# A hybrid convolutional decoder layer on eight cores: one queue for the first loads, matmuls that fill TensorE's early waits, and a last row tile in pieces

## Chip, cores and metric

The kernel runs on the 8 cores of one Trainium2 chip. Each core has its own prompt sequence of 2048 rows and 16 of the 128 sample sequences with 8 rows each; the cores don't exchange anything. The time is the device time of the slowest core, in microseconds. A change of 0.2% is about what a measurement of this kernel can tell from none.

## What is computed

The reference, cut to one layer (`x` has 1024 channels, `w_in` 2560 columns, the feed-forward part 2816):

```python
h = rmsnorm(x, norm_mix_g)
a_val, a_gate, b_gate, c_gate, b_in = split(h @ w_in)
u  = a_val * sigmoid(a_gate)                       # group A, 512 channels
ya = beta_a * silu(layernorm_per_head(causal_dwconv31(u) + bias))
yb = beta_b * b_gate * causal_dwconv3(c_gate * b_in)     # group B, 512 channels
x  = x + concat(ya, yb) @ w_out
h  = rmsnorm(x, norm_ffn_g)
gate, val = split(causal_dwconv3(h @ w_up))
x  = x + (silu(gate) * val) @ w_down
y  = rmsnorm(x, norm_final_g)
```

The last rows of each convolution's input are returned as well. Sixteen meta rows stand ahead of the prompt.

## The kernel before

A core has 2176 rows of its own and the meta rows. Stage 1 takes them in six chunks: chunk 0 has 272 columns (a meta tile of 16 rows and two tiles of 128), chunks 1 to 5 have 384 (three tiles of 128; the last tile of chunk 5 is the sample tile). Stage 2 is the up projection over 22 pairs of column blocks, stage 3 the down projection over 17 row tiles of 128 rows, with the final norm.

What a chunk i goes through at the start, with the names of the code: `load_xn(i)` (L541) loads its tiles x(i,0), x(i,1), x(i,2) from memory, 512 KB each (64 KB for the meta tile). `sq1` (L614) lets ScalarE square a tile and sum it, `root` (L619) takes the square root on ScalarE and the reciprocal on VectorE, `hn1` (L626) scales the tile on VectorE, and `T1` (L647) transposes it with eight matmuls on TensorE and copies the result out with ScalarE. `stA(i, c)` (L670), c from 0 to 3, is the projection of group A: 16 matmuls with the weights wA[c] (8 for the gate, 8 for the value), a Tanh on ScalarE and a product on VectorE, which writes `ub`. `stB(i, c)` (L760) is that of group B with wB[c], 24 matmuls. `spread` (L690) copies `ub` with 16 small transfers into U4, from which `conv` (L706) makes the convolution of width 31. Banks 4 to 7 of PSUM go round among the projections (`pj_bank`, L519), so the third projection block waits until the first was read.

The first loads, in before: SyncE issues the three tiles of chunk 0 at once, and those of chunk 1 behind the landing of x(0,1) (L552, L553; they go to buffers xe0 to xe2). ScalarE issues three small parameter loads. GpSimd issues wA[0] behind the landing of x(0,0), and wA[1] to wA[3] and wB[0] to wB[2] behind that of x(0,2) (L561, L577); then, behind the landing of wA[0], the tiles of chunk 2 and wB[3] (L863, L864). The weight loads convert from 4 bytes an element in memory to 2 bytes: wA[c] is 1 MB read and 512 KB written, wB[c] 1.5 MB read and 768 KB written; the profile gives the KB that are written.

The order of instructions on each engine is not the order of the code. `Prog.add` (L75) only records an operation with what it reads and writes and an assumed cost. `schedule` (L116) then plays the program through with these costs: whenever an engine is free it takes, of what is ready by then, the operation with the lowest `pos`, which is its place in the code. The order that comes out is fixed, and each engine runs it in turn, waiting at semaphores where the real time is later than the assumed one:

```python
now = [o for o in avail[e] if ready[id(o)] <= t0]
if now:
    o = min(now, key=lambda o: o.pos)
```

Transfers are assumed to share one server of 320 bytes per ns and to land 2 us later (L64, L65). So a change at one place makes a new plan for the whole kernel.

The code that leads into the chunk loop (L858 to L877) records chunk 0's norm and transposes, the loads of chunk 2, the constants, then stA(0, 0) to stA(0, 3), `halo(0)` and `setup_cb()`, and only after these `sq1(1, t)`, one `root` for the three tiles of chunk 1, and `hn1(1, t)` and `T1(1, t)`.

The end of the kernel (L1301 to L1314): for each row tile TensorE makes two halves of 512 columns, 22 matmuls each. VectorE adds each half to x2; ScalarE squares and sums the whole 1024 columns; square root, reciprocal; one VectorE instruction over 1024 columns multiplies with the root and with the gain gb3; SyncE stores 512 KB.

## Time and profile before

| | |
|---|---|
| median of 3 runs | 807.36 us (806.93 to 808.4) |
| the profiled execution | 805.48 us |
| its span on the slowest core, core 5 | 803.9 us |
| spans of cores 0 to 7 | 801.0, 803.1, 801.3, 802.7, 802.3, 803.9, 802.9, 799.4 us |
| TensorE busy | 770.4 us, 96% of the span, 4994 matmuls |
| VectorE, ScalarE, GpSimd busy | 557.8, 412.4, 211.4 us |
| chain that ended last, by engine | PE 84%, DMA 4%, issue 3%, ACT 3%, DVE 3% |

The page's view in 40 slices of 20 us has this for TensorE, its granted clock and the transfers:

```profile
PE   5799999999999999999999999999999999999995
...
PEclk9899999999999999999999999999999999999998
```

Each digit is a tenth of the slice. TensorE has idle time at both ends, and is busy elsewhere. A busy TensorE is not one at its peak: the ends of matmuls are modelled and overlap the next ones.

### The profile page before, as it was taken

Reading aid. Unit: us, or ns where it says so; the run is one execution under the profiler, and the core shown is the slowest. Engines: PE = TensorE matmul, PEld = TensorE weight load, DVE = VectorE, ACT = ScalarE, POOL = GpSimd, SP = SyncE. Lnnn points to the kernel's source line nnn. Section 1 sums busy time; section 2 is a strip of 40 time slices with the busy share of each in tenths; the row PEclk is TensorE's granted clock in tenths of the full one; section 3 lists DMA queues with packets and bytes.
Section 4 is the critical chain, followed back from the end, with each engine's and each line's share of the span. In section 5 each row is a group of like instructions: output and inputs, shape, how many; then the busy total and the mean of one; then the engine's idle time right before and its main releaser. Section 6 shows DMA issues by size and latency. Waiting matters only on the chain.

```text
span 803.9 us, 15076 instructions; the slowest of 8 cores (799.4 to 803.9 us)
## 1 busy us (share of the span) xinstructions
PE 770.4 (96%) x4994; PEld 400.9 (50%) x4994; DVE 557.8 (69%) x627; ACT 412.4 (51%) x648; POOL 211.4 (26%) x278
## 2 busy tenths in 40 slices
PE   5799999999999999999999999999999999999995
PEld 2566555556565644444445444445444444444442
DVE  4457557867797877789999999999899805333222
ACT  5447487696855576565645555555556303111111
POOL 5003101202141311354444434434444400000000
PEclk9899999999999999999999999999999999999998
DMA  8988955552696773131221311311312453523211
GB/s 202 176 176 156 179 144 147 120 197 62 145 205 177 160 184 135 34 59 32 44 47 31 55 35 30 59 32 34 54 29 38 99 157 124 192 105 113 96 53 53
DMA packets 40179, 83.81 MB, mean 104 GB/s; under 512 B 10115, under 2 KB 22915, under 8 KB 39958
## 3 DMA queue, kind: packets, MB, share of 16 engines
q1 hardware_dynamic: 32756, 55.42, 23.9%
q0 software_dynamic: 7056, 27.27, 20.5%
q8 instruction: 41, 0.67, 0.3%
q14 instruction: 36, 0.29, 0.1%
q10 hardware_dynamic: 290, 0.15, 0.1%
HBM read 80.90 MB, written 19.71 MB: 125 GB/s over the span
## 4 chain that ended last, share of the span: by engine, by line
PE 84%; DMA 4%; issue 3%; ACT 3%; DVE 3%; SPq 2%; POOL 0%; DVEq 0%; ACTq 0%; POOLq 0%
PE ps L1083 35%; PE ps L1291 20%; PE ps L665 14%; PE ps L828 6%; DMA arena<-xp 3%; PE ps L715 3%; ACT arena L499 3%; PE ps L1123 3%; DVE arena L503 2%; SPq L487 2%; PE ps L642 1%; DMA arena<-arena 1%; DVE arena L515 1%; DVE arena L508 1%; PE ps L737 0%
## 5 line engine op out<-in xcount | busy, mean ns | idle before, releaser
L1083 PE MATMUL ps<-arena 128*128 128x512 bf16 x1408 | 308.5, 378 | 0.8 <-ACT arena L499 0.3
L499 ACT ACTIVATE arena<-arena 128x168 f32<-128x168 f32 (+7 forms) x219 | 153.9, 709 | 235.2 <-DVE arena L508 133.8
L503 DVE SCALAR_TENSOR_TENSOR arena<-ps,arena 128x1020 f32<-128x1020 f32 (+2 forms) x200 | 234.5, 1191 | 17.4 <-ACT arena L499 8.9
L1083 PEld LDWEIGHTS ps<-arena 128*128 128x128 bf16 x1408 | 135.0, 97 | 163.3 <-issue 1.6
L503 DVE SCALAR_TENSOR_TENSOR arena<-arena 128x168 f32<-128x168 f32 (+10 forms) x217 | 187.7, 874 | 32.8 <-POOL arena L782 14.3
L665 PE MATMUL ps<-arena 128*128 128x384 bf16 (+1 forms) x960 | 160.2, 325 | 7.9 <-ACT arena L499 6.2
L1291 PE MATMUL ps<-arena 128*128 128x512 bf16 x748 | 161.6, 379 | 0.0
L508 POOL TENSOR_TENSOR arena<-arena 128x1020 bf16<-128x1020 f32 (+2 forms) x88 | 118.1, 1343 | 112.8 <-DVE arena L503 86.8
L499 ACT ACTIVATE arena<-ps,arena 128x1020 f32<-128x1020 f32 (+2 forms) x112 | 109.6, 987 | 51.1 <-PE ps L1083 50.6
L508 DVE TENSOR_TENSOR arena<-ps,arena 128x512 f32<-128x512 f32 (+4 forms) x98 | 60.9, 623 | 103.1 <-PE ps L1291 86.8
L665 PEld LDWEIGHTS ps<-arena 128*128 128x128 bf16 x960 | 93.2, 100 | 66.2 <-issue 12.9
L499 ACT ACTIVATE arena<-ps 128x384 f32<-128x384 f32 (+5 forms) x175 | 83.5, 488 | 65.8 <-PE ps L665 49.7
L1291 PEld LDWEIGHTS ps<-arena 128*128 128x128 bf16 x748 | 73.2, 98 | 88.0
L515 DVE RECIPROCAL arena<-arena 128x1 f32<-128x1 f32 (+3 forms) x55 | 62.8, 1149 | 66.0 <-ACT arena L499 66.0
L828 PE MATMUL ps<-arena 128*128 128x512 bf16 (+1 forms) x288 | 64.8, 379 | 0.0
L499 ACT ACT_TABLE_LOAD x41 | 52.6, 1283 | 21.2 <-DVE arena L503 14.4
L512 POOL COPY arena<-arena 128x64 f32<-128x64 f32 (+3 forms) x80 | 19.2, 241 | 131.5 <-DVE arena L503 88.6
L753 POOL TENSOR_SCALAR arena<-arena 128x384 bf16<-128x384 f32 (+1 forms) x24 | 20.3, 849 | 89.4 <-ACT arena L499 89.1
L828 PEld LDWEIGHTS ps<-arena 128*128 128x128 bf16 (+1 forms) x288 | 27.0, 97 | 32.5 <-issue 1.5
L715 PE MATMUL ps<-arena 128*32 128x384 bf16 (+2 forms) x768 | 30.9, 310 | 2.0 <-DMA arena<-arena 1.8
L642 PE MATMUL ps<-arena 128*128 128x128 bf16 (+2 forms) x288 | 22.2, 224 | 10.4 <-DVE arena L503 7.8
L782 POOL TENSOR_SCALAR arena<-arena 128x384 f32<-128x384 f32 (+2 forms) x24 | 16.8, 700 | 55.4 <-DVE arena L508 55.3
(41 smaller groups left out, 223.0 us busy)
## 6 DMA issues: line engine op xcount, KB each, us to landing
arena<-xp SPq DMA_DIRECT2D x29, 512.0 KB, 6.4
arena<-wup POOLq DMA_DIRECT2D x22, 512.0 KB, 6.5
x2d<-arena SPq DMA_DIRECT2D x17, 512.0 KB, 4.2
arena<-x2d SPq DMA_DIRECT2D x17, 512.0 KB, 5.6
yp<-arena SPq DMA_DIRECT2D x16, 512.0 KB, 2.7
arena<-arena SPq DMA_DIRECT2D x64, 97.8 KB, 3.5
arena<-wdn POOLq DMA_DIRECT2D x11, 512.0 KB, 6.1
arena<-winb POOLq DMA_DIRECT2D x4, 768.0 KB, 26.7
```

What stands on the lines that cost most here:

```text
L499: P.add("act", lambda e: e.activation(out=out, in_=in_, func=func, **kw), reads=reads, writes=writes, c=c - 60.0, table=TABLES.get(func), ...
L503: P.add("dve", lambda e: e.scalar_tensor_tensor(out=out, in0=in0, scalar=scalar, in1=in1, op0=op0, op1=op1), reads=reads, writes=writes, c ...
L508: P.add(eng, lambda e: e.tensor_tensor(out=out, in0=in0, in1=in1, op=op), reads=reads, writes=writes, c=c, name=name)
L515: P.add("dve", lambda e: e.reciprocal(out=ap, in_=ap), reads=keys, writes=keys, c=100.0 + 6.4 * fsz(ap), name="recip")
L642: ins = e.transpose(out=pv[:, k, 0:nt], in_=hn[h][0:nt, 128 * k:128 * k + 128], identity=ident_b[0:nt, 0:nt])
L665: ins = e.matmul(ps[:, b, 0:n], lhsT=wt[:, k, off:off + 128], rhs=hT[p][:, k, 0:n], start=(k == 0), stop=(k == 7))
L715: ins = e.matmul(ps[32 * q:32 * q + 32, b, 0:n], lhsT=L[:, 32 * c + 8 * q + m, :], rhs=U4[:, 4 * c + q, m:m + n], start=(m == 0), stop=(m ...
L753: P.add("pool", lambda e: e.tensor_scalar(out=mixT[i % 2][:, c, 0:n], in0=r, scalar1=prm[:, PBA + c:PBA + c + 1], scalar2=1.0, op0=ALU.mul ...
L828: ins = e.matmul(ps[0:nt, b, 0:512], lhsT=mixT[p][:, k, col:col + nt], rhs=w_out[:, k, 512 * hf:512 * hf + 512], start=(kk == 0), stop=(kk ...
L1083: ins = e.matmul(ps[:, b, :], lhsT=wv[:, k, 128 * gv:128 * gv + 128], rhs=h2T[:, k, c0:c0 + 512], start=(k == 0), stop=(k == 7))
L1123: ins = e.matmul(ps[:, b, 138 * gv:138 * gv + 138], lhsT=wv[:, k, 128 * gv:128 * gv + 128], rhs=h2T[:, k, c0:c0 + 138], start=(k == 0), st ...
L1291: ins = e.matmul(ps[:, b, :], lhsT=actT[:, k, col:col + 128], rhs=wd_slice(k, hf)[0], start=(k == 0), stop=(k == NJ - 1))
```

## The change

Four things. Chunk 1's tiles leave SyncE's queue: GpSimd issues them, behind wA[0] and ahead of wA[1], and all of wA and of wB[0] to wB[2] wait for the landing of x(0,1) now. The squares and the root of chunk 1 are recorded ahead of stA(0, 0), and the first Tanh waits for `st1_2`, which is that root's reciprocal. `keep_warm` adds 28 groups of four matmuls of 128 columns, 112 in all, whose results nobody reads: 10 groups that may run from the time that the identity matrix is there, 18 from the time that stA(0, 0) is through; their `pos` of a million lets the plan take them only where TensorE has nothing else that is ready. And the last row tile is made in three pieces of 512, 256 and 256 columns, each with its own sum of squares; the gain is multiplied in before the root is known, and the two halves are scaled by ScalarE and VectorE and stored through two queues.

```diff
-    load_xn(1, early=True, after=["xn1"])
...
     for c in range(4):
-        dma("pool", wA[c].rearrange("p k n -> p (k n)"), wina[c], writes=[f"wA{c}"], pool="wa", n=4, after=["xn0" if c == 0 else "xn2"])
+        dma("pool", wA[c].rearrange("p k n -> p (k n)"), wina[c], writes=[f"wA{c}"], pool="wa", n=4, after=["xn1"])
+        if c == 0:
+            load_xn(1, eng="pool", early=True, after=["xn1"])
...
     for c in range(3):
-        dma("pool", wB[c].rearrange("p k n -> p (k n)"), winb[c], writes=[f"wB{c}"], pool="wb", n=4, after=["xn2"])
+        dma("pool", wB[c].rearrange("p k n -> p (k n)"), winb[c], writes=[f"wB{c}"], pool="wb", n=4, after=["xn1"])
...
+    def keep_warm(count, after):
+        def f(e):
+            ins = None
+            for m in range(4):
+                ins = e.matmul(ps[:, 0, 128 * m:128 * m + 128], lhsT=ident_b, rhs=ident_b, start=True, stop=True)
+            return ins
+        for _ in range(count):
+            P.add("pe", f, reads=["ident_b"], writes=["ps0"], after=after, c=228.0, name="warm").pos = 10 ** 6
...
-        act(tmp[t][:, 0:n], psb(bg, n), AF.Tanh, [f"ps{bg}"], [f"tmp{t}"], scale=0.5)
+        act(tmp[t][:, 0:n], psb(bg, n), AF.Tanh, [f"ps{bg}"], [f"tmp{t}"], scale=0.5, after=["st1_2"] if (i, c) == (0, 0) else ())
...
-    for c in range(4):
-        stA(0, c)
-    halo(0)
-    setup_cb()
     for t in range(3):
         sq1(1, t)
     root(st1, 0, 3, "st1")
+    keep_warm(10, ["ident_b"])
+    for c in range(4):
+        stA(0, c)
+        if c == 0:
+            keep_warm(18, [f"ps{a_bank[(0, 0)]}"])
+    halo(0)
+    setup_cb()
...
+    def last_tile(n):
+        kind, row = tiles3[n]
+        s = n % NX2
+        col = row + (SEQ if kind == "s" else 0)
+        bq = [banks3[n], banks3[n] + 1, pair_slot()]
+        spans = [(0, 512), (512, 256), (768, 256)]
...
+        for q, (c0, w) in enumerate(spans):
...
+            P.add("pe", f, reads=wk + [f"at{k}" for k in range(NJ)], writes=[f"ps{bq[q]}"], c=NJ * w / 2.37, name=f"D{n}.{q}")
+            xa = x2[s][:, c0:c0 + w]
+            tt("dve", xa, pv, xa, ALU.add, [f"ps{bq[q]}", f"x2_{s}"], [f"xq{q}"])
+            act(hn3[:, c0:c0 + w], xa, AF.Square, [f"xq{q}", "st3"], ["junk3", f"st3_{3 + q}"], accum_out=st3[:, 3 + q:4 + q])
+            if q == 0:
+                P.add("dve", lambda e: e.tensor_scalar(out=st3[:, 6:7], in0=st3[:, 3:4], scalar1=1.0 / D, scalar2=EPS, op0=ALU.mult, op1=ALU.add),
+                      reads=["st3_3"], writes=["st3_6"], c=150.0, name="part")
+            if q == 1:
+                dve_stt(st3[:, 6:7], st3[:, 4:5], 1.0 / D, st3[:, 6:7], ALU.mult, ALU.add, ["st3_4", "st3_6"], ["st3_6"])
+            tt("dve", xa, xa, gb3[:, c0:c0 + w], ALU.mult, [f"xq{q}", "gb3"], [f"xq{q}"])
+        act(st3[:, 5:6], st3[:, 5:6], AF.Sqrt, ["st3_5", "st3_6"], ["st3_5"], scale=1.0 / D, bias=st3[:, 6:7])
+        recip(st3[:, 5:6], ["st3_5"])
+        act(x2[s][:, 0:512], x2[s][:, 0:512], AF.Copy, ["xq0", "st3_5"], ["xq0"], scale=st3[:, 5:6])
+        dma("act", dst[:, 0:512], x2[s][:, 0:512], reads=["xq0"], pool="yl", n=1)
+        P.add("dve", lambda e: e.tensor_scalar(out=x2[s][:, 512:D], in0=x2[s][:, 512:D], scalar1=st3[:, 5:6], scalar2=None, op0=ALU.mult),
+              reads=["xq1", "xq2", "st3_5"], writes=["xq1", "xq2"], c=600.0, name="fin")
+        dma("sp", dst[:, 512:D], x2[s][:, 512:D], reads=["xq1", "xq2"], pool="y", n=4)
```

## Rows read from the trace of the kernel before

**Rows 1.** Stretches of core 5: length, busy us (count) by engine, clock, DMA, GB/s

```profile
6.60:9.05 2.45, 0.00 (x1) 0.03 (x1) 2.11 (x4) 0.86 (x3) 0.57 (x3) 1.00 1.05 152
...
14.84:18.62 3.78, 3.78 (x16) 2.16 (x16) 0.00 (x0) 2.63 (x4) 1.18 (x3) 1.00 0.98 203
...
28.89:34.24 5.35, 5.35 (x40) 4.16 (x41) 3.03 (x4) 1.61 (x3) 0.00 (x0) 0.58 1.05 177
34.24:45.00 10.76, 10.76 (x74) 6.87 (x72) 6.77 (x9) 3.52 (x6) 1.13 (x1) 1.00 1.00 248
```

**Rows 2.** Timeline of core 5: start, length, idle time before and its end

```profile
20.34 3.36 PE L665 MATMUL ps<-arena 128*128 128x272 bf16 x16 [1.72 <-DMA arena<-wina]
24.25 1.06 ACT L499 ACTIVATE arena<-arena 128x1024 bf16<-128x1024 f32 x1 [2.95 <-DMA arena<-xp]
28.89 1.01 PE L642 MATMUL ps<-arena 128*128 128x128 bf16 x8 [5.18 <-DVE arena L503]
```

**Rows 3.** First loads on core 5, by tensor and window: issue and landing

```profile
L487 SPq DMA_DIRECT2D arena<-xp x2: 408/418/429, 1.5 to 2.0; - x2
DMA to landing us min/median/max: 4.3/5.7/7.2
...
L487 POOL DMA_DIRECT2D arena<-wina x4: 535/550/719, 4.4 to 10.8; - x4
...
DMA to landing us min/median/max: 8.8/12.3/16.7
...
L487 SPq DMA_DIRECT2D arena<-xp x1: 728/728/728, 7.1 to 7.1; - x1
DMA to landing us min/median/max: 16.9/16.9/16.9
...
L487 POOL DMA_DIRECT2D arena<-winb x4: 537/562/575, 11.3 to 15.5; - x4
...
DMA to landing us min/median/max: 20.5/26.7/35.8
...
L487 POOL DMA_DIRECT2D arena<-xp x3: 527/530/532, 13.8 to 15.0; - x3
DMA to landing us min/median/max: 28.6/30.0/30.7
```

**Rows 4.** Issues of the whole kernel: KB each, median us to landing

```profile
arena<-wup POOLq DMA_DIRECT2D x22, 512.0 KB, 6.5
```

**Rows 5.** Core 5, then core 7: TensorE from stA(0, 3) on; last chain

```profile
34.24 20.80 PE L665 MATMUL ps<-arena 128*128 128x272 bf16 x152
...
769.90 25.27 PE ps L1291 x117
...
31.39 20.80 PE L665 MATMUL ps<-arena 128*128 128x272 bf16 x152
...
769.94 20.73 PE ps L1291 x96
```

**Rows 6.** End of core 5: timeline of the last tile, landing of its store

```profile
795.33 0.69 DVE L508 TENSOR_TENSOR arena<-ps,arena 128x512 f32<-128x512 f32 x1 [4.13 <-PE ps L1291]
796.11 1.06 ACT L499 ACTIVATE arena<-arena 128x1024 bf16<-128x1024 f32 x1 [7.96 <-DVE arena L508]
797.35 0.29 ACT L499 ACTIVATE arena<-arena 128x1 f32<-128x1 f32 x1
797.75 0.17 DVE L515 RECIPROCAL arena<-arena 128x1 f32<-128x1 f32 x1 [1.73 <-ACT arena L499]
798.02 1.28 DVE L503 SCALAR_TENSOR_TENSOR arena<-arena 128x1024 f32<-128x1024 f32 x1
...
DMA to landing us min/median/max: 2.6/2.6/2.6
```

**Rows 7.** Groups by shape, whole kernel: count, busy us, mean ns

```profile
L508 DVE TENSOR_TENSOR arena<-ps,arena 128x256 f32<-128x256 f32 x4 | 1.7, 419 | 0.0
...
L499 ACT ACTIVATE arena<-ps 128x272 f32<-128x272 f32 x12 | 4.7, 394 | 5.6 <-PE ps L665 5.6
```

More of the change, by code:

```diff
@@ L493, in build, with act @@
     TABLES = {AF.Silu: "silu", AF.Tanh: "silu", AF.Sqrt: "sqrt"}
-    def act(out, in_, func, reads, writes, name="act", **kw):
+    def act(out, in_, func, reads, writes, name="act", after=(), **kw):
         c = 190.0 + 0.833 * fsz(in_)
@@ L498, in act @@
         c += 190.0 if "accum_out" in kw else 0.0
-        P.add("act", lambda e: e.activation(out=out, in_=in_, func=func, **kw), reads=reads, writes=writes,
+        P.add("act", lambda e: e.activation(out=out, in_=in_, func=func, **kw), reads=reads, writes=writes, after=after,
               c=c - 60.0, table=TABLES.get(func), name=name)
@@ L668, in mm8 @@
         return f
+    a_bank = {}
     def stA(i, c):
@@ L1300, in build, with f @@
             down_mm(n, hf, 0, KLEAD)
+    def last_tile(n):
[4 more added lines that the diff above has]
+        spans = [(0, 512), (512, 256), (768, 256)]
+        dst = ys if kind == "s" else yp[row:row + 128, :]
+        for q, (c0, w) in enumerate(spans):
+            pv = ps[:, bq[q], 0:w]
+            def f(e, pv=pv, c0=c0, w=w):
+                ins = None
+                for k in range(NJ):
+                    wt = wd_slice(k, c0 // 512)[0][:, c0 % 512:c0 % 512 + w]
+                    ins = e.matmul(pv, lhsT=actT[:, k, col:col + 128], rhs=wt, start=(k == 0), stop=(k == NJ - 1))
+                return ins
+            wk = sorted({wd_slice(k, 0)[1] for k in range(NJ)})
+            P.add("pe", f, reads=wk + [f"at{k}" for k in range(NJ)], writes=[f"ps{bq[q]}"], c=NJ * w / 2.37, name=f"D{n}.{q}")
[15 more added lines that the diff above has]
+        dma("sp", dst[:, 512:D], x2[s][:, 512:D], reads=["xq1", "xq2"], pool="y", n=4)
@@ L1301, in build @@
     for n, (kind, row) in enumerate(tiles3):
+        if n == len(tiles3) - 1:
+            last_tile(n)
+            break
         s = n % NX2
```

1 line of the change is left out of this document (added).

## The prediction

> **What bounds the kernel now.** I read the stretches of TensorE first, because it is busy for 96% of the span and only its gaps and its slow parts can give time back. Two places stand out: the first 34 us and the last 9. Then I read what ended the waits there, then the landings of the first loads, then core 7 beside core 5, then the last tile.
>
> In the first 34 us TensorE does little, and does it slowly. stA(0, 0) takes 3.78 us for 16 matmuls of 272 columns [rows 1], 236 ns each, 1.15 columns a ns: the 1.2 GHz level, although the granted clock reads 1.00 there. From 34.24 on the rate is 2.4 columns a ns (74 matmuls, 16 of 272 and 58 of 384 columns, 26,600 columns in 10.76 us). In 28.89 to 34.24 the granted clock is 0.58 on average with TensorE busy throughout, and then 1.00 [rows 1]. The waits: stA(0, 1) waits for wA[1] until 20.34; then the transposes of chunk 1 stand ahead of stA(0, 2) in the fixed order, and they wait until 28.89, after 5.18 us of idleness, for hn1, which waits for one root over all three tiles, so for x(1,2): ScalarE takes it up at 24.25 after 2.95 us of waiting for the transfer [rows 2]. So stA(0, 3) begins at 34.24, though wA[3] had landed long before, at 10.8 + 16.7 = 27.5 [rows 3]. From there TensorE runs without a gap for 20.80 us [rows 5].
>
> At the end, after the last matmul at 795.17 (769.90 + 25.27 [rows 5]), comes a serial chain: add, square, root, reciprocal, scale, to 799.30, and a store that lands 2.6 us after its issue [rows 6].
>
> **The front, step by step.** The first load of weights now waits for x(0,1), at 1.5 + 4.3 = 5.8, where it was issued at 4.4 [rows 3]. A load of this size by GpSimd, nearly alone, lands 6.5 us after its issue [rows 4]: wA[0] at 12.4, where it was 4.4 + 8.8 = 13.2. It is needed when chunk 0 is transposed, about 14.3 (14.84 before, and x(0,2), which landed at 2.0 + 7.2 = 9.2 beside these loads, comes a little sooner without them). Next in the queue are the three tiles of chunk 1. The tiles of chunk 2, through the same queue, landed from 42.4 (13.8 + 28.6) to 45.7 (15.0 + 30.7), 1.65 us apart [rows 3]: x(1,2) at 17.4, before at 7.1 + 16.9 = 24.0. Then wA[1] to wA[3], 1 MB read each. Fastest price: wB[0], 1.5 MB, landed at 11.3 + 20.5 = 31.8, 4.3 us behind wA[3], 2.9 us a MB; that gives wA[3] at 26.1. Slower price: between wA[0] at 13.2 and wA[3] at 27.5 both queues moved some 4.5 MB, 3.2 us a MB, and 4.5 MB from 12.4 on give 26.8. I take 26.6, as the first load also has x(0,2) beside it. Bounds for its start of use are 26.1 and 27.5, the second being no earlier landing at all.
>
> With that the order of events is: root of chunk 1 about 19 (17.4, a square of 1.06 and its sum, root 0.29, reciprocal 0.17 [rows 6]), three hn1 of 1.28 each, transposes from 20.5 to 23.5, stA(0, 1) about 20.3, stA(0, 2) at wA[2], about 23.6, stA(0, 3) at 26.7. That is **7.5 us** ahead of 34.24. Chunk 1's transposed tiles are there by 25, needed at 28.6.
>
> Does that gain last? The cores answer it. Core 7 starts stA(0, 3) at 31.39, 2.85 us ahead of core 5; the stretch behind it takes 20.80 us on both; its last matmul ends at 790.67, 4.5 us ahead [rows 5]. So a lead at this point is kept to the end. What could absorb part of 7.5 us is the next loads: moved by 7.5, the stretch ends at 47.5, and wB[3] landed at 15.5 + 35.8 = 51.3 [rows 3]. stB(1, 0) can run first, 24 matmuls of 384 columns, 3.9 us at 2.4 columns a ns, so stB(0, 3) is due at 51.4, just behind the old landing. The tiles of chunk 2 land at 42.4 to 45.7 [rows 3] and are squared on ScalarE inside the stretch, which must empty the banks in the same order; its last third, where I expect them, moves to 40.6 to 47.5. I take off 0.4 for both; the most is 1.5, the last tile's landing against the middle of that third. Front: **7.1 us**, bounds 5.2 (27.5, and 1.5 lost) and 8.1.
>
> The other edits of the front I cost at nothing. GpSimd issues three more transfers, 0.53 us each [rows 3], and holds a memset and selects behind the landing at 5.8; they feed work beyond 34 us, and without that cover they would cost their own 2 us. SyncE loses three issues and has no others before the spread. The first Tanh waits for the reciprocal of chunk 1, about 19; behind it on ScalarE are copies of chunk 1's transposes, and who waits is stA(0, 2), for the bank, at 23.6: 4 us of slack, less a table load. Squaring chunk 1 first saves two table switches of ScalarE, off the path. The first 10 groups fall in gaps like 6.60 to 9.05 [rows 1]; at the slow rate (236 ns for 272 columns, so 111 ns for 128) they take 4.4 us, which can push the first transposes by 2 us, but those of x(0,2) come at 12 and are not touched. The 18 groups are 72 matmuls: 3.9 us at 2.4 GHz, from 16.2 to 20.1, just ahead of wA[1]; at 111 ns they are 8.0 us. The faster clock itself shortens stA(0, 0) to stA(0, 2) by 1.9 us each, but these lie ahead of a landing. Its worth is that stA(0, 3) and what follows start at full rate, which they did at 34.24 already.
>
> The Trainium skill, TensorE: Matmul & The Clock Gate, section Part 1: The HAM clock gate, says that the throttled state is the default and activity releases it. The 236 ns agree with it, the 1.00 in the clock column doesn't; by the column the groups would always cost 3.9 us and the slow rival below had no chance, by the rule it has one, and the sum is the same.
>
> **The end.** TensorE's columns stay the same; more matmuls of 256 columns cost at most 0.1. After the last matmul the new chain is: 0.17 of handover, add of 256 columns 0.42 [rows 7], square of 256 columns and its sum 0.50 (394 ns for 272 columns [rows 7], and the sum, which made 1.16 of 1.06 [rows 6], costs 0.1), root 0.29, reciprocal 0.17, scaling of 512 columns 0.62 (half of 1.06, and a fixed part, the dearer of the two halves), and four handovers of 0.09: 2.53. Before it was 4.13. Saved 1.6. The stores are half as large and go through two queues; the row is 2.6 for 512 KB [rows 6], I take 0.3 off, with 0 and 0.6 as ends. The multiplication with the gain hides beside the square; uncovered it is 0.4. End: **1.8 us**, bounds 1.2 and 2.3.
>
> Sum: 7.1 + 1.8 = 8.9. The profiled execution took 805.48 us (span 803.9 and 1.6 around it) and comes to 796.6; the median of the runs, 807.36, stands 1.9 above it, so I forecast 798.5. 0.2%, or 1.6 us, is what a measurement can tell.
>
> **Rivals.** (1) *Less of the lead.* One queue delivers later than I priced, or the new plan puts a transpose of chunk 1, a copy, or a square of chunk 2 ahead of work that was ready. For it: the plan is remade for the whole kernel, from costs that assume 2 us of latency where the row has 6.5 us for a load that should then take 5.3. Against: core 7. stA(0, 3) at 29 to 32, gain 2.2 to 5.2 and the end: 800.4 to 803.4. Chance 0.25. The Trainium skill, DMA: Bandwidth & Descriptors, section SWDGE vs HWDGE vs iDMA, speaks against moving tiles to GpSimd: its descriptors lie in SBUF and VectorE can lock it out, while SyncE's transfers are immune; no row here shows a longer issue than 0.78 us on either.
>
> (2) *Given back later.* Chunk 1's spread and the loads of w_out meet more transfers, since the queues are full until 51 us; the lead shrinks to 2 or 3 us by 130 us: about 802.5 to 803.5. For it: transfers at a share of 1.00 to 1.05 in rows 1. Against: core 7 gained another 1.65 us behind that point. Chance 0.08.
>
> (3) *The front does not move*, because stA(0, 3) still waits for something at 34; the end alone is left: 807.36 - 1.8 = 805.6. Chance 0.04.
>
> (4) *Slower.* The 18 groups stand in TensorE's fixed order ahead of stA(0, 1), and run at 1.2 GHz. stA(0, 0) from 14.3 to 18.1, the groups until 26.1, stA(0, 1) 3.4 us to 29.5, three transposes of 1.01 [rows 2] to 32.5, stA(0, 2) 3.8 to 36.3, and stA(0, 3) itself slow by 1.9: 4.0 us late, less 1.8 of the end: 809.6. It decides from where the groups end after about 22, so only if the clock has not risen by then. Against: in before it rose within 5.35 us of gapless work [rows 1], and stA(0, 0) with the groups is longer than that. Chance 0.03.
>
> (5) *More*: 26.1 for wA[3], full 2.3 at the end, and a lead that grows as core 7's did: about 795.5. Chance 0.05.
>
> **How the numbers follow.** My forecast, 796.5 to 800.4, has 0.55. The range goes up over rival 1 and most of 2, and down to rival 5: 795.5 to 803.5. Left out are 3, 4 and the tails, under 0.2. Faster by over 0.2%: all but rival 4 and part of 3, 0.93; within 0.2%: 0.04; slower: 0.03.
>
> **What would show it.** wA[0] lands by 12.4, x(1,2) by 17.5, wA[3] by 26.6; stA(0, 3) starts within 0.3 us of wA[3]'s landing; TensorE's matmuls of 272 columns take about 116 ns from stA(0, 0) on; no idle of 5 us; a table load fewer or two; the gapless stretch of 20.80 us starts near 27; last matmul near 788.0, and 2.5 us from it to the last scaling. The prediction is wrong if wA[3] lands before 27 and stA(0, 3) starts after 29 (then the order is to blame), if the stretch starts at 27 and the last matmul comes after 790.5 (given back later), or if the groups end after 22.

## Result and profile after

| | before | after |
|---|---|---|
| median of the runs | 808.4 us (7 runs) | 803.48 us (7 runs, 802.67 to 804.66) |
| ratio to before, 95% interval | | 0.9941, 0.9928 to 0.9955 |
| the profiled execution | 805.48 us | 803.38 us |
| span of the slowest core | 803.9 us (core 5) | 801.8 us (core 4) |
| last matmul ends, mean of 8 cores (latest) | 793.3 (795.1) | 792.2 (794.8) |

The change gives 0.6%, some 4.8 us, where 8.9 were forecast. The direction is right and the size is little over half of the forecast; 803.48 us lies 0.02 us inside the upper edge of the range, just above where rival 1 (less of the lead) ends. The two profiled executions differ by 2.1 us only, because that of before was a quick one, 1.9 us under the median of the first three runs. A difference of one profiled pair is therefore read with care below, and sizes are taken from the ratios. The ratios, and the medians of the kernels below, leave out disturbed runs, in which the cores of a die show a lower granted clock; the 808.4 of this table still holds one, of 954.5 us, and is 807.9 without it.

TensorE in the first 55 us of core 4, the slowest core of the changed kernel (timeline of TensorE: start, length, the line and form, the count, and in brackets the idle time before it and what ended it):

```profile
8.93 3.81 PE L656 MATMUL ps<-arena 128*128 128x128 bf16 x36
12.67 0.91 PE L643 MATMUL ps<-arena 16*128 16x16 bf16 x16
15.38 0.67 PE L643 MATMUL ps<-arena 128*128 128x128 bf16 x8 [1.80 <-DVE arena L503]
...
17.31 3.78 PE L675 MATMUL ps<-arena 128*128 128x272 bf16 x16 [0.94 <-ACT arena L499]
20.89 5.01 PE L656 MATMUL ps<-arena 128*128 128x128 bf16 x72
25.74 0.61 PE L643 MATMUL ps<-arena 128*128 128x128 bf16 x8
26.18 2.02 PE L675 MATMUL ps<-arena 128*128 128x272 bf16 x16
28.04 1.06 PE L643 MATMUL ps<-arena 128*128 128x128 bf16 x16
28.93 2.02 PE L675 MATMUL ps<-arena 128*128 128x272 bf16 x16
31.11 20.89 PE L675 MATMUL ps<-arena 128*128 128x384 bf16 x152 [0.17 <-ACT arena L499]
```

L656 are the idle groups, L643 the transposes, L675 the projections. What the reader is to see, beside [rows 1, 2, 5]: TensorE no longer idles for 5 us; the gapless stretch starts at 31.11 and no longer at 34.24; but stA(0, 0) begins at 17.31 and not at 14.84, behind groups that stand from 8.93 to 12.74, and it is as slow as before. From 26.18 on, stA(0, 1) and stA(0, 2) take 2.02 us each; stA(0, 1) took 3.36 before. And the stretch begins with 384 columns: the new plan puts a block of chunk 1 ahead of stA(0, 3), so it doesn't start with wA[3] any more.

The same core by stretches (as [rows 1]: length, busy time and count of TensorE, its weight loads, VectorE, ScalarE, GpSimd, granted clock, share of the transfer engines, GB/s):

```profile
8.93:12.38 3.45, 3.45 (x34) 3.45 (x34) 3.00 (x5) 1.21 (x3) 3.45 (x7) 1.00 0.50 77
15.38:15.79 0.41, 0.41 (x8) 0.41 (x9) 0.00 (x0) 0.00 (x0) 0.00 (x0) 1.00 0.55 180
17.31:20.89 3.58, 3.58 (x16) 2.31 (x17) 0.00 (x0) 2.02 (x3) 1.57 (x3) 0.50 1.05 303
20.89:22.62 1.73, 1.73 (x18) 1.73 (x17) 0.00 (x0) 1.09 (x3) 0.00 (x0) 0.50 0.96 161
22.62:25.70 3.08, 3.08 (x58) 3.08 (x57) 2.15 (x3) 2.32 (x5) 0.00 (x0) 1.00 1.06 158
```

The 36 matmuls of the first groups (nine of the ten) take 3.81 us, 106 ns each until 12.38, the 1.2 GHz level, whatever the clock column says there (last section). At 12.38 the clock rises, and the transposes of x(0,2), eight matmuls in 0.67 us where the slow rate takes 1.01 [rows 2], still have it. But TensorE has idled for 1.80 us ahead of them, and at 15.79, with the last of them, the clock falls; stA(0, 0) runs at 0.50. It is full again from 22.62, inside the 18 groups, whose matmuls go from 107 ns to 55 ns there. It is the same on all eight cores: up at 11.9 to 14.3 us, down at 15.3 to 17.7, up again at 20.1 to 23.2. So the first ten groups did raise the clock, and it was lost again before the real work came.

The first weights, on cores 4 and 5 of the changed kernel (one tensor's issues: durations in ns, first and last issue in us; then the time from issue to landing, where the least is that of wA[0]); core 4 first:

```profile
L487 POOL DMA_DIRECT2D arena<-wina x4: 565/581/722, 8.0 to 11.4; - x4
...
DMA to landing us min/median/max: 8.1/16.4/21.0
```
```profile
L487 POOL DMA_DIRECT2D arena<-wina x4: 567/585/719, 7.7 to 11.0; - x4
...
DMA to landing us min/median/max: 5.6/13.8/18.5
```

Issue and landing of wA[0] are 8.0 and 16.1 on core 4, 7.7 and 13.3 on core 5; in before they were 4.4 and 13.2 [rows 3]. Over all cores, landings in us (mean and latest):

| | before | after | forecast |
|---|---|---|---|
| x(0,1) | 6.8, 8.5 | 7.0, 8.1 | 5.8 |
| wA[0] | 13.3, 14.6 | 14.3, 16.5 | 12.4 |
| x(1,2) | 23.1, 24.1 | 19.7, 22.0 | 17.4 |
| wA[3] | 27.3, 28.3 | 29.9, 32.4 | 26.6 |
| wB[3] | 51.5, 52.6 | 54.2, 55.8 | not priced |

The end of core 4 (timeline, as [rows 6]; then the last piece of its chain, and the landing of its two stores):

```profile
794.90 0.42 DVE L508 TENSOR_TENSOR arena<-ps,arena 128x256 f32<-128x256 f32 x1 [0.73 <-PE ps L1331]
795.42 0.42 ACT L499 ACTIVATE arena<-arena 128x256 bf16<-128x256 f32 x1 [1.89 <-DVE arena L508]
...
796.02 0.29 ACT L499 ACTIVATE arena<-arena 128x1 f32<-128x1 f32 x1
...
796.41 0.16 DVE L515 RECIPROCAL arena<-arena 128x1 f32<-128x1 f32 x1
796.67 0.72 ACT L499 ACTIVATE arena<-arena 128x512 f32<-128x512 f32 x1 [0.36 <-DVE arena L515]
...
DMA to landing us min/median/max: 2.0/2.3/2.5
```

From the last matmul (794.8) to the end of the last scaling (796.67 + 0.72) it is 2.6 us, where before had 4.13. From the last matmul to the end of the span it is 7.0 us, on the mean of the cores too, and was 8.8.

### The profile page after: what moved, and what is told of

It reads as the page before. It is cut to its first block, busy times and chain, and to the rows that moved or that the text cites. A ratio compares the mean times of both kernels' runs of the same rounds, so it can differ in the third digit from the quotient of the medians.

```text
span 801.8 us, 15311 instructions; the slowest of 8 cores (797.0 to 801.8 us)
## 1 busy us (share of the span) xinstructions
PE 773.3 (96%) x5070; PEld 409.9 (51%) x5128; DVE 558.4 (70%) x633; ACT 414.7 (52%) x653; POOL 213.7 (27%) x281
## 4 chain that ended last, share of the span: by engine, by line
PE 87%; DVE 4%; issue 3%; ACT 2%; SPq 2%; DMA 1%; POOL 0%; DVEq 0%; ACTq 0%; POOLq 0%
PE ps L1099 35%; PE ps L1307 19%; PE ps L675 16%; PE ps L841 6%; PE ps L728 3%; PE ps L1139 2%; SPq L487 2%; ACT arena L499 2%; DVE arena L503 2%; PE ps L1331 1%; PE ps L643 1%; PE ps L656 1%; DVE arena L508 1%; DMA arena<-arena 1%; DVE arena L515 1%
## 5 line engine op out<-in xcount | busy, mean ns | idle before, releaser
L1099 PE MATMUL ps<-arena 128*128 128x512 bf16 x1375 | 304.8, 378 | 2.7 <-DVE arena L503 0.7
L503 DVE SCALAR_TENSOR_TENSOR arena<-ps,arena 128x1020 f32<-128x1020 f32 (+2 forms) x200 | 234.4, 1191 | 17.4 <-ACT arena L499 8.4
L1099 PEld LDWEIGHTS ps<-arena 128*128 128x128 bf16 x1408 | 135.0, 97 | 163.4 <-issue 1.8
L503 DVE SCALAR_TENSOR_TENSOR arena<-arena 128x168 f32<-128x168 f32 (+11 forms) x217 | 186.6, 867 | 39.1 <-POOL arena L795 19.3
L675 PE MATMUL ps<-arena 128*128 128x384 bf16 (+1 forms) x960 | 156.8, 321 | 4.3 <-ACT arena L499 4.2
L1307 PE MATMUL ps<-arena 128*128 128x512 bf16 x689 | 151.2, 379 | 0.8
L675 PEld LDWEIGHTS ps<-arena 128*128 128x128 bf16 x960 | 91.8, 99 | 61.4 <-issue 9.6
L1307 PEld LDWEIGHTS ps<-arena 128*128 128x128 bf16 x704 | 68.9, 98 | 82.8
L499 ACT ACT_TABLE_LOAD x41 | 52.6, 1283 | 19.1 <-DVE arena L503 13.7
L512 POOL COPY arena<-arena 128x64 f32<-128x64 f32 (+3 forms) x80 | 19.4, 243 | 129.2 <-DVE arena L503 83.9
L795 POOL TENSOR_SCALAR arena<-arena 128x384 f32<-128x384 f32 (+2 forms) x24 | 17.5, 728 | 64.6 <-DVE arena L508 64.6
L728 PEld LDWEIGHTS ps<-arena 128*32 128x32 bf16 x768 | 20.7, 98 | 15.2 <-issue 8.2
## 6 DMA issues: line engine op xcount, KB each, us to landing
arena<-xp POOLq DMA_DIRECT2D x6, 512.0 KB, 21.5
```

What stands on the lines that cost most here:

```text
L499: P.add("act", lambda e: e.activation(out=out, in_=in_, func=func, **kw), reads=reads, writes=writes, after=after, c=c - 60.0, table=TABLE ...
L503: P.add("dve", lambda e: e.scalar_tensor_tensor(out=out, in0=in0, scalar=scalar, in1=in1, op0=op0, op1=op1), reads=reads, writes=writes, c ...
L512: P.add(eng, lambda e: e.tensor_copy(out=out, in_=in_), reads=reads, writes=writes, c=c, name=name)
L675: ins = e.matmul(ps[:, b, 0:n], lhsT=wt[:, k, off:off + 128], rhs=hT[p][:, k, 0:n], start=(k == 0), stop=(k == 7))
L728: ins = e.matmul(ps[32 * q:32 * q + 32, b, 0:n], lhsT=L[:, 32 * c + 8 * q + m, :], rhs=U4[:, 4 * c + q, m:m + n], start=(m == 0), stop=(m ...
L795: P.add("pool", lambda e: e.tensor_scalar(out=ac, in0=zb[:, c, 0:fw], scalar1=w[0], scalar2=1.0, op0=ALU.mult, op1=ALU.mult), reads=[f"z{c ...
```

## Experiments

Four theories stood against each other. **W**: the groups stand in the way, ahead of work that is ready. **L**: the load stream starts too late, at the landing of x(0,1). **K**: the groups pay, by the clock. **D**: the plan's new order gives the lead back later. Each session has its own runs of before.

| kernel | median us | ratio, 95% interval | stretch starts | last matmul, mean (latest) |
|---|---|---|---|---|
| session 1: before | 807.28 | | | |
| no groups | 804.24 | 0.9971, 0.9959 to 0.9982 | 30.5 | 791.6 (794.7) |
| without the first 10 groups | 804.57 | 0.9967, 0.9955 to 0.998 | 29.0 | 792.0 (796.7) |
| loads early, no groups | 800.04 | 0.9918, 0.9902 to 0.9934 | 28.7 | 790.8 (792.9) |
| before with the last tile in pieces | 805.27 | 0.9978, 0.9967 to 0.9988 | 32.7 | 793.0 (795.8) |
| session 2: before | 807.48 | | | |
| the changed kernel again | 803.36 | 0.9951, 0.9934 to 0.9968 | 31.0 | 792.1 (795.0) |
| old loads, new order, no groups | 806.42 | 0.9987, 0.9975 to 0.9998 | | 796.1 (798.4) |
| loads early, old order, no groups | 799.83 | 0.9907, 0.9891 to 0.9923 | 28.5 | 790.1 (791.7) |
| loads early, 8 groups | 799.76 | 0.9914, 0.9888 to 0.994 | 26.7 | 788.0 (790.2) |
| session 3: before | 806.90 | | | |
| loads early, old order, 8 groups | 800.50 | 0.9925, 0.9897 to 0.9954 | 27.9 | 789.9 (791.8) |
| loads early, 8 groups, again | 799.34 | 0.9903, 0.9881 to 0.9925 | 26.9 | 787.8 (789.6) |
| loads late, 8 groups | 804.43 | 0.9965, 0.9951 to 0.9979 | 28.6 | 791.2 (796.1) |
| loads early, all 28 groups | 802.35 | 0.9943, 0.9922 to 0.9964 | 30.5 | 791.4 (795.2) |

The two right columns come from the one profiled execution of each kernel: the mean over 8 cores of the start of the gapless stretch, and of the end of the last matmul. In before the stretch starts at 33.2, in the changed kernel at 30.7.

**No groups.** The changed kernel without its 28 groups; the order of everything else stays as it is.

```diff
-    keep_warm(10, ["ident_b"])
     for c in range(4):
         stA(0, c)
-        if c == 0:
-            keep_warm(18, [f"ps{a_bank[(0, 0)]}"])
```

> The changed kernel without any of the 28 groups of idle matmuls; all other instructions and their order on every engine are the same. Theory W (the groups stand in the way): stA(0, 0) starts at 14.9 instead of 17.4, stA(0, 1) with the landing of wA[1], the gapless stretch 1.5 to 2.5 us earlier on the cores whose loads come early (30.1 before), and the ratio to the kernel before falls from 0.9941 to about 0.991. Theory L (the load stream starts later and that sets the end): stretch on the cores with late loads unchanged at 31, ratio 0.994. Theory K (the groups pay by the clock): stA(0, 0), stA(0, 1) and stA(0, 2) each take 3.4 to 3.8 us instead of 2.0 for the last two, stretch at 32 to 33, ratio 0.996 or above.

Measured: stA(0, 0) starts at 14.9 on the mean and not at 17.4, so the first groups do hold up real work, by 2.5 us. But the time does not fall. On core 7, the slowest:

```profile
15.64 3.79 PE L675 MATMUL ps<-arena 128*128 128x272 bf16 x16 [2.00 <-DMA arena<-wina]
25.32 1.01 PE L643 MATMUL ps<-arena 128*128 128x128 bf16 x8 [5.90 <-DVE arena L503]
26.13 3.12 PE L675 MATMUL ps<-arena 128*128 128x272 bf16 x16
```

Without groups, TensorE waits for wA[0], and then 5.90 us for chunk 1's tiles, until 25.32; in the changed kernel the groups ended at 25.70. On the four other cores with late loads the transposes start at 23.9 to 24.5. So there the groups stand before work that comes 0.4 to 1.8 us earlier, and the faster clock behind them (stA(0, 1) in 2.02 us and not 3.07 to 3.83) pays for it. W alone is not what makes the change small. The latest last matmul is the same with and without them, 794.8 and 794.7.

**Without the first 10 groups**; the 18 stay.

```diff
-    keep_warm(10, ["ident_b"])
```

> The changed kernel without the first 10 groups; the 18 behind stA(0, 0) stay, all else is in the same order. Theory W: the first ten push the gain's broadcast by 2.4 us and the first transposes with it, so stA(0, 0) starts at 14.9, the 18 groups end near 23 instead of 25.7, and the stretch starts 1 to 2 us earlier where the loads are early: ratio 0.991 to 0.992. Theory L: no change on cores with late loads, ratio 0.994. Theory K needs the 18 alone: same as W here, and faster than the kernel with none of the groups.

Measured: stA(0, 0) back at 15.1, the stretch 1.7 us earlier than in the changed kernel, and no gain in the time. The clock rises once, at 18.0 to 20.7 us, and does not fall again before 90 us: without the first ten groups it is up earlier for good than with them (20.1 to 23.2). What the mean gains, the late cores do not: the latest last matmul is 796.7. On the four slowest cores the conv of chunk 1 comes after 2.6 to 4.1 us of idleness and takes 4.3 to 4.5 us for 2.8.

**Loads early, no groups.** The first experiment, with the load stream waiting for the meta tile, the first to land:

```diff
-        dma("pool", wA[c].rearrange("p k n -> p (k n)"), wina[c], writes=[f"wA{c}"], pool="wa", n=4, after=["xn1"])
+        dma("pool", wA[c].rearrange("p k n -> p (k n)"), wina[c], writes=[f"wA{c}"], pool="wa", n=4, after=["xn0"])
         if c == 0:
-            load_xn(1, eng="pool", early=True, after=["xn1"])
+            load_xn(1, eng="pool", early=True, after=["xn0"])
...
-        dma("pool", wB[c].rearrange("p k n -> p (k n)"), winb[c], writes=[f"wB{c}"], pool="wb", n=4, after=["xn1"])
+        dma("pool", wB[c].rearrange("p k n -> p (k n)"), winb[c], writes=[f"wB{c}"], pool="wb", n=4, after=["xn0"])
```

> As the kernel without the groups, and the whole queue of first loads waits for the meta tile x(0,0), which lands at 3.2, instead of x(0,1). Theory L: loads issue from 4.4 on, wA[3] lands 2 to 3 us earlier than in the kernel without the groups (27 instead of 30 on the mean core), wB[3] at 51.5 instead of 54.2, and the time falls by 2 to 3 us against that kernel. Theory W: what the groups took is back already, so nothing more than 0.5 us. A third way: x(0,1) and x(0,2) land later beside the weights and eat it up, so stA(0, 0) starts after 16.

Measured: 4.2 us less than the same kernel with late loads, in the same session, and intervals that lie apart. wA[0] lands at 13.0 on the mean (13.6 latest; with late loads 13.9 and 15.5), x(1,2) at 18.0 (18.9; 19.4 and 21.8), wA[3] at 27.6 (28.3; 29.4 and 31.6). L holds: the start condition alone costs the change about 4 us. Core 5 of this kernel:

```profile
14.61 3.69 PE L675 MATMUL ps<-arena 128*128 128x272 bf16 x16 [0.94 <-ACT arena L499]
21.49 1.01 PE L643 MATMUL ps<-arena 128*128 128x128 bf16 x8 [3.20 <-DVE arena L503]
22.30 3.29 PE L675 MATMUL ps<-arena 128*128 128x272 bf16 x16
...
28.50 3.80 PE L675 MATMUL ps<-arena 128*128 128x384 bf16 x27 [0.17 <-ACT arena L499]
```

Chunk 1's transposes start at 21.49, stA(0, 1), at 22.30, is still slow, and the stretch starts at 28.50.

**Before with the last tile in pieces.** Only `last_tile` is added to before:

```diff
     for n, (kind, row) in enumerate(tiles3):
+        if n == len(tiles3) - 1:
+            last_tile(n)
+            break
```

> The kernel before with the last row tile in three pieces and nothing else; all instructions ahead of the last tile are in the order of before. The step of the prediction says 1.8 us, bounds 1.2 and 2.3; the difference between span and last matmul went from 8.7 to 7.0 us in the two profiles. So a ratio of 0.9978, and an end of 7.0 us behind the last matmul. If the end gave more than that, the front gave less than 3 us of the measured 4.8.

Measured: 0.22% less, 1.8 us, by the ratio (2.0 between the medians). From the last matmul to the end of the span: 7.0 us, in before 8.75.

**The changed kernel again**, unchanged, to see how firm its number is.

> The changed kernel once more, beside the other three on one chip, so that they can be set against it and not only against the kernel before. Ratio 0.994 again; slowest core's last matmul near 794.5.

Measured: 803.36 us; the ratio is 0.1% higher than the first time, and the intervals overlap. Its latest last matmul is 795.0.

**Old loads, new order.** The changed kernel without groups, with the loads of before:

```diff
+    load_xn(1, early=True, after=["xn1"])
...
-        dma("pool", wA[c].rearrange("p k n -> p (k n)"), wina[c], writes=[f"wA{c}"], pool="wa", n=4, after=["xn1"])
-        if c == 0:
-            load_xn(1, eng="pool", early=True, after=["xn1"])
+        dma("pool", wA[c].rearrange("p k n -> p (k n)"), wina[c], writes=[f"wA{c}"], pool="wa", n=4, after=["xn0" if c == 0 else "xn2"])
...
-        dma("pool", wB[c].rearrange("p k n -> p (k n)"), winb[c], writes=[f"wB{c}"], pool="wb", n=4, after=["xn1"])
+        dma("pool", wB[c].rearrange("p k n -> p (k n)"), winb[c], writes=[f"wB{c}"], pool="wb", n=4, after=["xn2"])
```

> The kernel without the groups, with the same order on TensorE and VectorE, but with the first loads as in the kernel before: chunk 1 through SyncE's queue, weights from 4.4 on through GpSimd's. Theory L says that what costs is the later start, not the number of queues: wA[3] at 27.4 and wB[3] at 51.5 as in before, x(1,2) at 23 to 24, so the first transposes of chunk 1 at 28, the gapless stretch at 34, and a ratio of 0.999 to 1.000 (the end gives 0.998, the new order takes about as much). If one queue did nothing for the order of arrival, this kernel would be as fast as the one without the groups, 0.997.

Measured: 0.13% under before, less than the last tile alone gives (0.22%), though the intervals overlap. The new order needs the new loads: it puts a transpose of chunk 1 ahead of stA(0, 1), and that waits until x(1,2) is there. Core 3:

```profile
27.53 1.01 PE L642 MATMUL ps<-arena 128*128 128x128 bf16 x8 [9.36 <-DVE arena L503]
```

**Loads early, old order, no groups.** Before with three edits: the last tile in pieces, chunk 1 behind wA[0] on GpSimd's queue, and that queue behind the meta tile. The squares of chunk 1 stay behind `setup_cb()`.

```diff
-    load_xn(1, early=True, after=["xn1"])
...
-        dma("pool", wA[c].rearrange("p k n -> p (k n)"), wina[c], writes=[f"wA{c}"], pool="wa", n=4, after=["xn0" if c == 0 else "xn2"])
+        dma("pool", wA[c].rearrange("p k n -> p (k n)"), wina[c], writes=[f"wA{c}"], pool="wa", n=4, after=["xn0"])
+        if c == 0:
+            load_xn(1, eng="pool", early=True, after=["xn0"])
...
-        dma("pool", wB[c].rearrange("p k n -> p (k n)"), winb[c], writes=[f"wB{c}"], pool="wb", n=4, after=["xn2"])
+        dma("pool", wB[c].rearrange("p k n -> p (k n)"), winb[c], writes=[f"wB{c}"], pool="wb", n=4, after=["xn0"])
```

> The kernel before with the last tile in pieces (its order of instructions on TensorE, ScalarE and VectorE, no groups), and only the loads changed: one queue, started at the meta tile's landing. Loads as in the early kernel: x(1,2) at 18, wA[3] at 27.6. The idle time ahead of chunk 1's transposes falls from 5.2 us by what x(1,2) gains, the stretch starts at 29 to 30 instead of 34.2, and the last matmul is 4 to 5 us earlier: ratio 0.992. If the order of the changed kernel costs 1 us or more in 50 to 300 us, this one beats the early kernel without groups (0.9918); if not, it is slower than that by the two table loads, 0.993 to 0.995.

Measured: 0.9907, against 0.9978 of the last tile alone: the queue in order of need, started early, is worth 0.7%, 5.7 us, with no other order and no group. Against the new order (0.9918) there is no difference that can be told.

**Loads early, 8 groups.** The changed kernel with the load stream behind the meta tile, none of the first 10 groups, and 8 for 18 behind stA(0, 0):

```diff
-    keep_warm(10, ["ident_b"])
...
-            keep_warm(18, [f"ps{a_bank[(0, 0)]}"])
+            keep_warm(8, [f"ps{a_bank[(0, 0)]}"])
```

> The early kernel without groups, with 8 groups behind stA(0, 0), all else in the same order. Theory K: they lift the clock, so stA(0, 1) takes 2.0 us and not 3.3, and as they end by about 21, ahead of the first hn1 of chunk 1, they delay nothing: the stretch starts 1.3 to 1.5 us earlier, ratio 0.990. Theory W: they delay stA(0, 1) by as much as they gain, ratio 0.992.

The ratio rests on four runs that lie far apart, 797.79 to 803.94, so the kernel was run again in the next session.

> The early kernel with 8 groups in the new order once more, since its interval was wide (0.9888 to 0.9940). Its profile had the last matmul of the slowest core at 790.2, 2.7 us ahead of the kernel without groups. If that is real: ratio 0.989 to 0.990. If it was luck with the loads: 0.992.

Measured: 799.34 us (798.05 to 799.74), ratio 0.9903; the best of all. Core 2 of the second one, its slowest:

```profile
15.12 3.79 PE L675 MATMUL ps<-arena 128*128 128x272 bf16 x16 [0.94 <-ACT arena L499]
18.70 2.93 PE L656 MATMUL ps<-arena 128*128 128x128 bf16 x32
21.47 0.61 PE L643 MATMUL ps<-arena 128*128 128x128 bf16 x8
21.92 2.02 PE L675 MATMUL ps<-arena 128*128 128x272 bf16 x16
23.77 1.06 PE L643 MATMUL ps<-arena 128*128 128x128 bf16 x16
24.67 2.02 PE L675 MATMUL ps<-arena 128*128 128x272 bf16 x16
26.85 8.35 PE L675 MATMUL ps<-arena 128*128 128x384 bf16 x55 [0.17 <-ACT arena L499]
```

32 matmuls fill the wait and end when the transposes are ready; stA(0, 1) takes 2.02 us where it took 3.29 without them. The stretch starts at 26.9 on the mean, 1.8 us earlier than without groups. That is K, for groups that are few enough. How much of it reaches the time is less certain: the last matmuls of the two profiled executions are 2.8 to 3.0 us apart, the ratios 0.04 to 0.15%, with intervals that overlap.

**Loads early, old order, 8 groups**: the kernel with the old order, and behind stA(0, 0)

```diff
+        if c == 0:
+            keep_warm(8, [f"ps{a_bank[(0, 0)]}"])
```

> The kernel with the old order, the end in pieces and the early single queue, and 8 groups between stA(0, 0) and stA(0, 1); nothing else moves. stA(0, 1) waits for wA[1] until 21.5 and the groups end by then, so they can delay nothing. Theory K: the clock rises sooner and the matmuls of stA(0, 1) and what follows gain up to 1.5 us; but in this order TensorE waits afterwards for hn1 of chunk 1 anyway (1.9 us on one core), so most of it is lost: ratio 0.990, within 0.001 of the kernel without the groups (0.9907). If the groups pay in full here too, 0.989.

Measured: 0.9925, against 0.9907 without them; no gain. The groups make stA(0, 1) as quick as in the new order, but here the stretch begins with stA(0, 3), at 28.31 on core 2, the slowest, and wA[3] lands at 27.3 on the mean: most of what the groups win lies ahead of that landing. The 0.7 us that is left at the start of the stretch (27.9, and 28.5 without groups) is gone at the first conv (60.2 and 60.1 on the mean): TensorE of core 2 waits 2.35 us for ScalarE until 51.5, and its clock is at half rate from 51.9 to 55.3.

```profile
21.93 2.02 PE L675 MATMUL ps<-arena 128*128 128x272 bf16 x16
...
28.31 4.01 PE L675 MATMUL ps<-arena 128*128 128x272 bf16 x28
```

**Loads late, 8 groups.** The changed kernel with 8 groups, its load condition kept:

```diff
-    keep_warm(10, ["ident_b"])
...
-            keep_warm(18, [f"ps{a_bank[(0, 0)]}"])
+            keep_warm(8, [f"ps{a_bank[(0, 0)]}"])
```

> The changed kernel with its late start of the loads, but 8 groups behind stA(0, 0) and none of the first 10. Theory W: the 20 surplus groups cost, so the stretch starts at 27 to 28 on cores whose loads come early (30.1 with all groups), and the ratio is 0.992 to 0.993. Theory L: the slowest core is one with late loads, its stretch is at 30 with or without the surplus, so the ratio stays at 0.994 to 0.996 although the mean core is 2 us better.

Measured: 804.43 us, 5.1 us more than with early loads in the same session. The spans of its cores (us, mean granted clock):

```profile
core 0: 792.5 us, clock 0.999
core 1: 800.1 us, clock 0.993
core 2: 798.9 us, clock 0.994
core 3: 798.1 us, clock 0.998
core 4: 793.4 us, clock 0.997
core 5: 801.7 us, clock 0.992
core 6: 797.6 us, clock 0.996
core 7: 803.1 us, clock 0.991
```

In one execution the cores lie 10.6 us apart. Those where x(0,1) landed at 5.7 to 6.0 (cores 0, 2, 4, 6) have wA[0] by 12.0 and x(1,2) by 17.5; their neighbours (7.3 to 8.1) have them at 15.1 to 15.8 and 20.4 to 21.7. Three of the four with the early landing are faster than all of the others; a fast core gains nothing for the metric.

**Loads early, all 28 groups.** Only the load condition of the changed kernel differs, on the three lines shown above:

```diff
-after=["xn1"]
+after=["xn0"]
```

> The changed kernel with all its 28 groups, and only the condition of the first loads altered from the landing of x(0,1) to that of x(0,0). Theory L: loads arrive 2 to 3 us earlier, wA[3] at 27.5, and the last matmul is 2 to 3 us earlier: ratio 0.991. Theory W: the groups hold stA(0, 0) at 17.4 and stA(0, 1) at 25.7 whatever the loads do, so the stretch stays at 30 to 31 and the ratio at 0.994 to 0.995. The plan comes out in another order behind stA(0, 1), which may move it by 1 us either way.

Measured: 0.9943, and 3.0 us above the version with 8 in the same session, though its loads land as early (wA[3] at 27.1). stA(0, 0) starts at 17.4 again. Here, where the loads are no longer late, the 28 groups stand in the way; W holds for early loads. The plan of this kernel has another order too (its stretch starts with stA(0, 3), as in before), so it is not a pure test of the groups.

Put together: the early start of the loads gains 4.2 us without groups and 5.1 us with 8, but only 1.0 us with all 28 (803.4 to 802.35), and by the ratios nothing that can be told (0.9941 and 0.9951, then 0.9943). Taking the groups out of the changed kernel gains nothing. Either of the two holds the front late by itself, and only without both is the kernel near 800 us.

## Where the prediction was wrong, and where it was right

**The end** was right: 1.8 us forecast, 1.8 measured by the last tile alone. The new chain was 2.6 where 2.53 was summed, and a store landed 2.3 us after its issue at the median of two (0.3 less than 2.6, as taken).

**The front step failed at its first term**, the start of the load stream: "The first load of weights now waits for x(0,1), at 1.5 + 4.3 = 5.8". 5.8 was core 5's landing [rows 3], one of the three earliest in before; the eight cores had 5.6 to 8.5, and the metric is the slowest core. The price "6.5 us after its issue" for wA[0] came from a lone load much later [rows 4]; measured are 5.6 us on core 5 and 8.1 on core 4. In each of the pairs 0 and 1, 2 and 3, 4 and 5, 6 and 7, the core that issued first had wA[0] by 13.3, the other at 15.6 to 16.5. So the late cores had x(1,2) at 21.5 to 22.0 and wA[3] at 31.0 to 32.4, not at 17.4 and 26.6. With the condition moved to the meta tile the same order gave 18.0 and 27.6 on the mean, and 4.2 us. The forecast priced the wait of GpSimd's queue as the harmless part (wA[0] even earlier than before) and never asked what it costs on the core where x(0,1) comes last.

**It failed a second time where it costed the groups at nothing** ("The other edits of the front I cost at nothing"). Cores 0, 2 and 6 of the changed kernel show it by themselves. They had the early loads that were forecast, wA[0] at 12.2 to 12.4 and x(1,2) at 17.1 to 17.3, and still started the stretch at 30.1 to 31.0 and not at 26.7, as their groups stood until 24.8 to 25.7. In the version with late loads and 8 groups core 4, with x(1,2) at 17.5, started it at 26.4. VectorE had the first tile of chunk 1 scaled 1.6 to 2.9 us ahead of the groups' end on cores 0, 2, 5 and 6, and 0.1 to 1.2 us on the other four. So the late loads hold the late cores, the 28 groups the early ones.

**One queue in order of need** was right and is the source of the front's gain: 5.7 us when it starts early (ratios of two sessions). The forecast of 17.4 for x(1,2) holds there with 17.7 to 18.0. The changed kernel's account, from medians and ratios: 1.8 for the end and 5.7 for the queue, less 4.2 for its late start, leaves 3.3; measured are 3.0 without groups (medians of session 1) and 4.1 to 4.9 with all of them. The remark that no issue takes longer than 0.78 us holds for the first loads only: SyncE's issues in `spread` take up to 2.4 us on core 5 of before.

**The groups in detail.** Three readings were wrong. First, the first 10 "can push the first transposes by 2 us, but those of x(0,2) come at 12 and are not touched". They pushed the first by 3.6 (12.67, was 9.05), and the push went on through the copy and the root of ScalarE and the scaling of VectorE, to the transposes of x(0,2). Core 4 of the changed kernel, timeline of all engines:

```profile
13.12 0.28 ACT L499 ACTIVATE arena<-ps 128x128 bf16<-128x128 bf16 x1 [2.98 <-PE ps L643]
...
13.68 0.17 DVE L515 RECIPROCAL arena<-arena 128x1 f32<-128x1 f32 x1 [0.91 <-ACT arena L499]
13.95 1.28 DVE L503 SCALAR_TENSOR_TENSOR arena<-arena 128x1024 bf16<-128x1024 f32 x1
```

ScalarE idles 2.98 us until TensorE has made the first transposes; the root of x(0,2) stands behind that copy in its fixed order. Second, the forecast has the matmuls of 272 columns at about 116 ns from stA(0, 0) on; they took 236 ns, as the clock that the first ten groups had raised fell again behind a wait of 1.80 us ahead of the transposes of x(0,2). Third, the 18 groups took 4.8 us on core 4 and ended at 25.7 (forecast: 3.9, until 20.1), later than the 22 that the prediction itself names as a sign of being wrong, and as the point from which rival 4 decides. That rival's 809.6 us did not come true all the same: on core 4 VectorE had scaled the first tile of chunk 1 at about 25.0, so the groups held up 0.8 us only, and the clock had risen inside them, so the next block was quick. On core 2, with early loads, that tile was scaled at about 22.9 and the groups stood until 24.8. Rival 4 had the right place and the wrong cover. What the 28 groups are worth as a whole stays open: with late loads, 0.1% by the medians of the changed kernel (803.36 and 803.48) against 804.24 without them, 0.2 to 0.3% by the ratios, nothing by the latest last matmul.

**"So a lead at this point is kept to the end"** is roughly true. The lead over before in us, means over 8 cores of the profiled executions:

| | stretch starts | first conv | conv of chunk 1 | conv of chunk 3 | conv of chunk 5 | last matmul |
|---|---|---|---|---|---|---|
| after | 2.5 | 0.2 | 2.3 | 0.7 | 1.1 | 1.1 |
| loads early, old order | 4.6 | 3.3 | 4.1 | 2.9 | 3.3 | 3.2 |
| loads early, no groups | 4.5 | 2.7 | 4.4 | 2.0 | 2.4 | 2.5 |
| loads early, 8 groups, again | 6.3 | 3.6 | 5.9 | 5.4 | 5.8 | 5.5 |

(The profiled execution of before was quick by 1.9 us, and the leads are low by up to that; where in the kernel it was quick isn't known.) The new order loses 1.8 to 2.7 us ahead of the first conv, the old one 1.3. But the new order has 8 matmuls of 384 columns more between the two points, 208 where the old one has 200: some 1.3 us of work moved, not lost, and 1.7 to 2.3 us come back by the conv of chunk 1. From chunk 3 on the leads stay within 0.5 us in all four. From the start of the stretch to the end the changed kernel loses 1.4 us, the old order 1.4, the other two 2.0 and 0.8. So D, an order that gives the lead back, isn't shown: part of every lead is lost, in the old order too, and in the time there is no difference that can be told (800.04 and 799.83).

The sum of front and end would have been met with early loads and 8 groups in place of 28: the stretch at 26.7 to 26.9, and 799.34 us, where 26.7 and 798.5 were forecast for the change as it is. It was met there partly by another way than the forecast's, since the stretch begins with a block of chunk 1 and no longer waits for wA[3].

**Rival 1** is what happened, in part by its first reason (the queue delivers later than priced) and at the end of its numbers: the stretch at 29 to 32, 800.4 to 803.4 us; 803.48 was measured. It does not name the groups. **Rival 2** has the same time in its band, but starts its stretch at 27. **Rivals 3 and 5** fell. The table load or two that ScalarE was to save did not show either: 41 before and after.

**To carry over.** Price a wait for a landing, and all that is queued behind it, from the slowest core's landing, not from the profiled core's; where a stream of loads feeds the start, hang it on the smallest tile that lands first. A queue in order of need is worth more than the fillers, and a filler must be short enough to end when the real work is ready, since the engine's order is fixed: with early loads 28 groups took 3.0 us more than 8, and whether 8 are better than none is not shown by the times. The faster clock that fillers bring can be lost again in a wait behind them, as it was here at 15.79.
